# Writing a dense table of expert gates: one-hot matmuls on TensorE against indirect DMAs of summed totals

## The edit

The one-hot matmuls, the transposes of the picks, the scaled one-hots of ACT, the sums from PSUM and the six stores are gone. DVE treats one token block after the other (`block_picks`). For a dense block it then compares every pick with all 128 picks of its token, in 8 pieces of 16 x 128, multiplies by the gates and sums, so that each pick carries the whole gate of its expert for that token (equal picks then write equal totals). POOL writes these totals with 384 indirect DMAs of 128 elements each into `gates_scratch`, which SP has filled with zeros by 16 DMAs between the loads of the `query` tiles. POOL makes the low halves of U tiles 0 to 27 only; from tile 28 on DVE makes them, one after every 17 units of pick work (a unit is one top-16 instruction of 128 elements). The loads of the gated activations start at U tile 122, behind all 384 writes, where before they started at tile 100; ACT's high halves of the first four gated pieces move from tiles 112 to 115 to tiles 126 and 127.

```diff
+KEYS_PER = 4
+EXP_AT = (9, 34, 59, 83)
+UI_BY_GP = 28
+LOW_EVERY = 17
+SPREAD_FROM = 24
+HEAD_ORDER = [(0, h) for h in range(6)] + [(1, 0), (0, 6), (1, 1), (0, 7), (1, 2), (1, 3), (1, 4), (2, 0), (1, 5), (2, 1),
+              (1, 6), (2, 2), (1, 7), (2, 3), (2, 4), (2, 5), (2, 6), (2, 7)]
+SCATTERS = [(tb, h, k) for tb, h in HEAD_ORDER for k in range(TOPK)]
+GATES_AT = 122
...
# SP
-            stream("query", "w_query", 16)
+            sp.wait_ge(S("cum_zero"), 2)
+            for u in range(16):
+                fetch(TILE[f"query{u}"], io["w_query"][u])
+                sp.dma_start(gates_d[:, u * JG:(u + 1) * JG, :], zeros.to_broadcast([P, JG, TD]))\
+                    .then_inc(S("gates_zeroed"), 16)
...
-                if j == SPREAD_AT + TD // 4 // SPREADS + 6:
-                    for k in range(2):
-                        sp.wait_ge(S(f"gates_parked{k}"), 16 * (TD // TG // 2))
+                if j == GATES_AT:
+                    for tb in range(NB - 1):
+                        sp.wait_ge(S(f"scattered{tb}"), 16 * PK)
                     for b in range(NV):
                         gated(b)
...
# PE
-            def spread(n):
-                b = spread_block(n)
-                for k in range(2):
-                    block_free(pe, b + k)
-                    pe.wait_ge(S("shares_ready"), 4 * n + 2 * k + 2)
-                    for q in range(2):
-                        last = mm(bank(b + k)[:, 2 * P * q:2 * P * (q + 1)], hots[n % 3][:, 2 * k + q, :],
-                                  hbg[n % 3][k][:, q, :], True, True)
-                    last.then_inc(PE, 1)
...
# ACT
-                if PK - 16 <= j < PK - 12:
-                    high_of_gated(j - (PK - 16))
+                if j in (PK - 2, PK - 1):
+                    for b in range(2 * (j - PK + 2), 2 * (j - PK + 3)):
+                        high_of_gated(b)
...
# DVE
+            def paced(ins, work):
+
+                beat[0] += work
+                if beat[0] >= LOW_EVERY:
+                    beat[0] -= LOW_EVERY
+                    if ui_low[0] < PK:
+                        low(HALF[TILE[f"ui{ui_low[0]}"]])
+                        ui_low[0] += 1
+                return ins
...
+                if tb < NB - 1:
+                    link(STT(fa, first, float(P), second, ALU.mult, ALU.add))
+                    for c in range(0, P, TOPK):
+                        same, shared = (a.rearrange("p (c k) -> p c k", k=P) for a in (eq, prod))
+                        paced(link(TT(same, fa.unsqueeze(1).to_broadcast([P, TOPK, P]),
+                                      fa[:, c:c + TOPK].unsqueeze(2).to_broadcast([P, TOPK, P]), ALU.is_equal)), 8 * work)
+                        paced(link(TT(shared, same, to.unsqueeze(1).to_broadcast([P, TOPK, P]), ALU.mult)), 9 * work)
+                        paced(link(v.tensor_reduce(second[:, c:c + TOPK], shared, AX, ALU.add)), 8 * work)
+                    link(TS(fb, fa, float(TD), token[:, tb:tb + 1], ALU.mult, ALU.add))
+                    v.tensor_copy(first.bitcast(U32), fb).then_inc(S("picks_ready"), 1)
...
+            for tb in range(NB):
+                block_picks(tb, 1 if tb >= 1 else 0)
+            while ui_low[0] < PK:
+                low(HALF[TILE[f"ui{ui_low[0]}"]])
+                ui_low[0] += 1
...
# POOL
+            def spread(n):
+
+                tb, h, k = SCATTERS[n]
+                c = h * TOPK + k
+                if k == 0:
+                    if h:
+                        gp.wait_ge(S(f"scattered{tb}"), 16 * h * TOPK)
+                    else:
+                        gp.wait_ge(S("picks_ready"), tb + 1)
+                g.indirect_dma_start(out=gates_d.rearrange("p j t -> (p j t)").unsqueeze(1),
+                                     out_offset=bass.IndirectOffsetOnAxis(
+                                         ap=picks[:, tb, c:c + 1].bitcast(U32), axis=0),
+                                     in_=picks[:, tb, P + c:P + c + 1], in_offset=None).then_inc(S(f"scattered{tb}"), 16)
+            done = 0
+            for j in range(UI_BY_GP):
                 low(f"ui{j}")
+                if j == SPREAD_FROM:
+                    gp.wait_ge(S("gates_zeroed"), 16 * 16)
+                if j >= SPREAD_FROM:
+                    for n in range(2):
+                        spread(done)
+                        done += 1
+            for n in range(done, len(SCATTERS)):
+                spread(n)
```

More of the change, by code:

```diff
@@ L43 @@
 NV = 6
-TG = 64
 TD = T - P
@@ L76 @@
 KEYS_FIRST = 4
-SPREAD_AT, SPREADS = 46, 2
-PICKS_AT = (21, 29, 36, 44)
-SPREAD_OF = [[n for n in range(TD // 4) if n // SPREADS == j - SPREAD_AT] for j in range(PK)]
+KEYS_PER = 4
[7 more added lines that the diff above has]
+GATES_AT = 122
 STAGES = []
@@ L199 @@
 for _j in range(PK):
[L200 to L204, removed]
+    _keys = KEYS_PER if KEYS_FIRST + KEYS_PER * _j < 16 else 0
+    stage(f"ui{_j}", ["T"] + ["B"] * _keys, True, lambda k, j=_j: ("sc_ready", KEYS_FIRST + KEYS_PER * j + k + 1))
 for _v in range(PK):
@@ L232 @@
             if _split:
-                _sem = "low_by_gp" if _name.startswith("ui") or _name in FFN_BY_GP else "low_by_ve"
+                _by_gp = _name[:2] == "ui" and int(_name[2:]) < UI_BY_GP or _name in FFN_BY_GP
+                _sem = "low_by_gp" if _by_gp else "low_by_ve"
                 _lows[_sem] = _lows.get(_sem, 0) + 1
@@ L385, in build @@
         mg2s = ar("mg2_hi", B, KD, T, F32R), ar("mg2_lo", B + 4096, KD, T, F32R)
-        pq, scb = ar("pq", B, 16), ar("scb", B + 8192, 4)
+        pq = ar("pq", B, 16)
         tops, topi, topf = (ar(n, B + 10240 + k * 1024, NB, 16 * TOPK) for k, n in
@@ L396, in build @@
         eq, prod = (ar(n, B + 16400 + k * 2048, 1, 2048)[:, 0, :] for k, n in enumerate(("eq", "prod")))
[L397 to L402, removed]
+        zeros = ar("zeros", B + 26128, 1, TD)
         ga4 = ar("ga4", B + 24080, 4)
@@ L426, in build @@
         one_col = sm(2 * HEADS - 1)
-        token = sm(1)
+        token = sm(NB)
         epsc, silu_c = V("eps"), sm(KD)
@@ L461, in upper_here @@
             eng.wait_ge(S("pe_done"), HIGH_DONE[b])
-        def spread_block(n):
-            return BLOCK[f"ui{SPREAD_AT + n // SPREADS}"] + 2 * (n % SPREADS)
         def tile_here(eng, t):
@@ L1022, in key_scores @@
             def key_scores(n):
-                b = BLOCK[f"keys{n}"] if n < KEYS_FIRST else BLOCK[f"ui{n - KEYS_FIRST}"]
+                b = BLOCK[f"keys{n}"] if n < KEYS_FIRST else BLOCK[f"ui{(n - KEYS_FIRST) // KEYS_PER}"] + (n - KEYS_FIRST) % KEYS_PER
                 block_free(pe, b)
@@ L1085, in _ @@
                 expert_in(j)
[L1086 to L1092, removed]
+                for n in range(KEYS_FIRST + KEYS_PER * j, min(KEYS_FIRST + KEYS_PER * (j + 1), 16)):
+                    key_scores(n)
             for v in range(PK):
@@ L1459, in key_copy @@
             def key_copy(n):
-                b = BLOCK[f"keys{n}"] if n < KEYS_FIRST else BLOCK[f"ui{n - KEYS_FIRST}"]
+                b = BLOCK[f"keys{n}"] if n < KEYS_FIRST else \
+                    BLOCK[f"ui{(n - KEYS_FIRST) // KEYS_PER}"] + (n - KEYS_FIRST) % KEYS_PER
                 block_here(act, b)
[L1462 to L1479, removed]
+                A(pq[:, n, :], bank(b), ACT.Copy).then_inc(S("sc_ready"), 1)
             def high_of_gated(b):
@@ L1494, in _ @@
                 high_after(TILE[f"ui{j}"])
[L1495 to L1498, removed]
+                for n in range(KEYS_FIRST + KEYS_PER * j, min(KEYS_FIRST + KEYS_PER * (j + 1), 16)):
+                    key_copy(n)
+                if j in EXP_AT:
+                    act.wait_ge(S("best_ready"), EXP_AT.index(j) + 1)
                     A(bexp, fa, ACT.Exp).then_inc(S("best_exp"), 1)
[L1500 to L1509, removed]
-                if PK - 16 <= j < PK - 12:
-                    high_of_gated(j - (PK - 16))
+                if j in (PK - 2, PK - 1):
+                    for b in range(2 * (j - PK + 2), 2 * (j - PK + 3)):
+                        high_of_gated(b)
             for v in range(PK):
@@ L2119, in _, with top16 @@
             lane_base = [0]
-            def top16(vals, idx, src, w):
+            beat = [0]
+            ui_low = [UI_BY_GP]
+            def paced(ins, work):
[6 more added lines that the diff above has]
+                return ins
+            def top16(vals, idx, src, w, work):
                 go = lanes(ve, S("lane_step"), 4, lane_base[0])
@@ L2123, in top16 @@
                 for j in range(4):
-                    go(v.max(vals[j][:, 0:8], src[j]))
+                    paced(go(v.max(vals[j][:, 0:8], src[j])), work)
                 for j in range(4):
-                    go(v.max_index(idx[j][:, 0:8], vals[j][:, 0:8], src[j]))
+                    paced(go(v.max_index(idx[j][:, 0:8], vals[j][:, 0:8], src[j])), work)
                 for j in range(4):
-                    go(v.match_replace(spare[:, j, 0:w], vals[j][:, 0:8], src[j], NEG))
```

(109 more changed lines are left out.)

## The computation

```python
def peer_ffn(h, w_query, sub_keys, u_tab, v_tab):        # h: 512 tokens x 1024
    q = (h @ w_query).reshape(bsz, seq, 8, 2, 128)
    scores = einsum('blhcd,hckd->blhck', q, sub_keys)    # 16 rows of 128 scores for each token
    s_top, i_top = top_k(scores, 16)
    cand_s = s_top[..., 0, :, None] + s_top[..., 1, None, :]          # 16 x 16 candidates of a head
    cand_i = i_top[..., 0, :, None] * 128 + i_top[..., 1, None, :]
    best_s, pos = top_k(cand_s, 16)
    expert_idx = take_along_axis(cand_i, pos)            # 8 heads x 16 experts
    gates = softmax(best_s)
    # for each token t: out[t] = sum over picked experts of gate * gelu(h[t] . u_tab[e]) * v_tab[e]
```

## The kernel as it stood

| what | before |
|---|---|
| time, median of 3 runs (range) | 3056.66 us (3056.61 to 3058.41) |
| the profiled execution, time and span | 3056.85 us, 3055.0 us |
| PE busy, share of the span | 2985.6 us, 98% |
| DVE, ACT, POOL busy | 2047.8, 1227.6, 745.1 us |
| PE busy in 2100 to 2200 and 2200 to 2300 us (U tiles with one-hot matmuls) | 100.00 and 100.00 us |
| PE busy in 2340 to 2400 us (U tiles alone) | 60.00 us |
| GELU of the first and of the last U tile, start | 1740.9 and 2506.6 us |
| sums of the picks (`picks<-prod`), first and last start | 1850.3 and 1983.1 us |
| POOL's rest of a tile, mean of 170 | 2484 ns |
| load of a 128 x 384 piece of `gates_scratch`, first start | 2357.5 us |

### One profiled run, no edit

The page is one execution under the profiler, slowest core; times in us unless marked ns, Lnnn a source line. Parts: engine busy times, 40 slices in busy tenths (PEclk is TensorE's granted clock), DMA queues, the critical chain, the costliest instruction groups (busy, mean ns, idle before and its releaser), DMA issues.

```text
span 3055.0 us, 37566 instructions
## 1 busy us (share of the span) xinstructions
PE 2985.6 (98%) x13961; PEld 2464.0 (81%) x13961; DVE 2047.8 (67%) x3402; ACT 1227.6 (40%) x2166; POOL 745.1 (24%) x443
## 2 busy tenths in 40 slices
PE   8999999999999989999999999999999999999999
PEld 7877787887877765676767888888888889999999
DVE  6678534357798879945664489957772107888887
ACT  4266232223322332223543333389994223333332
POOL 0000000003304100000000135533334447656651
PEclk9999999999999999999999999999999999999999
DMA  6156435554444455433212334438577458999995
GB/s 219 54 189 224 139 104 207 190 195 152 132 172 172 138 185 203 156 118 108 79 42 80 97 127 138 145 125 234 174 223 218 154 214 287 342 367 376 337 370 211
DMA packets 310392, 564.92 MB, mean 185 GB/s; under 512 B 124345, under 2 KB 164409, under 8 KB 309825
## 3 DMA queue, kind: packets, MB, share of 16 engines
q1 hardware_dynamic: 185376, 460.18, 43.7%
q0 software_dynamic: 22528, 67.19, 5.7%
q10 hardware_dynamic: 102304, 35.13, 4.5%
HBM read 489.51 MB, written 139.98 MB: 206 GB/s over the span
## 4 chain that ended last, share of the span: by engine, by line
PE 87%; DVE 9%; ACT 2%; issue 1%; DMA 0%; POOL 0%; ACTq 0%; DVEq 0%
PE psum L669 87%; DVE psum L1906 1%; DVE wl L1530 1%; ACT wh L1108 1%; DVE trig L1625 0%; DVE yb L1742 0%; DVE trig L1627 0%; DVE trig L1628 0%; DVE trig L1630 0%; DVE trigw L1626 0%; DVE trigw L1629 0%; DVE lb L1733 0%; DVE st L1983 0%; DVE cs L1740 0%; DVE y L1744 0%
## 5 line engine op out<-in xcount | busy, mean ns | idle before, releaser
L669 PE MATMUL psum<-h_hi,wh 128*128 128x512 f32 x2144 | 857.8, 400 | 32.5 <-DVE h_lo L1674 13.2
L2308 POOL TENSOR_TENSOR wl<-ring,wh 128x1024 fp32r<-128x1024 f32 x170 | 422.0, 2484 | 1769.8 <-ACT wh L1108 1769.8
L669 PE MATMUL psum<-h_hi,wl 128*128 128x512 f32 x2144 | 850.0, 396 | 0.0
L669 PE MATMUL psum<-h_lo,wh 128*128 128x512 f32 x2144 | 849.9, 396 | 0.0
L1530 DVE TENSOR_TENSOR wl<-ring,wh 128x1024 fp32r<-128x1024 f32 (+2 forms) x322 | 375.8, 1171 | 548.9 <-ACT wh L1108 548.0
L1108 ACT ACTIVATE wh<-ring 128x1024 fp32r<-128x1024 f32 (+2 forms) x492 | 504.6, 1028 | 572.3 <-PE psum L669 547.9
L669 PEld LDWEIGHTS psum<-h_hi,wh 128*128 128x128 f32 x2144 | 407.0, 190 | 134.0 <-issue 40.9
L669 PEld LDWEIGHTS psum<-h_hi,wl 128*128 128x128 f32 x2144 | 406.3, 190 | 95.5
L669 PEld LDWEIGHTS psum<-h_lo,wh 128*128 128x128 f32 x2144 | 406.9, 190 | 89.1 <-issue 1.7
L669 PE MATMUL psum<-ews_hi,wh 128*128 128x384 f32 x1024 | 347.2, 339 | 0.0
L669 PE MATMUL psum<-ews_lo,wh 128*128 128x384 f32 x1024 | 346.5, 338 | 0.0
(11 more groups left out here) (398 smaller groups left out, 4068.7 us busy)
## 6 DMA issues: line engine op xcount, KB each, us to landing
ring<-tables SPq DMA_DIRECT2D x256, 512.0 KB, 4.3
rows_scratch<-tables SPq DMA_DIRECT2D x128, 512.0 KB, 5.0
acts_scratch<-ga SPq DMA_DIRECT2D x128, 256.0 KB, 2.2
gates_scratch<-stage ACTq DMA_DIRECT2D x6, 4096.0 KB, 21.6
abuf<-acts_scratch SPq DMA_DIRECT2D x128, 192.0 KB, 5.9
gbuf<-gates_scratch SPq DMA_DIRECT2D x128, 192.0 KB, 7.8
ring<-w_up SPq DMA_DIRECT2D x44, 512.0 KB, 3.6
ring<-w_modb SPq DMA_DIRECT2D x32, 512.0 KB, 3.8
```

The source lines that it names most:

```text
L669: return nc.tensor.matmul(out, lhsT, rhs, start=first, stop=last, **kw)
L2308: g.tensor_tensor(wl, slot(WHOLE_OF[e], 0, D), wh.bitcast(F32), ALU.subtract)\
```

## On the chip

New time over old: 1.0057, so slower.

The changed kernel takes 3073.51 us (median of 8 runs, 3071.47 to 3076.97) against 3056.64 us before (3053.66 to 3058.41): ratio 1.0057, 95% interval 1.0046 to 1.0068. It is 0.6% slower. The profiled execution took 3074.7 us, its span is 3072.6 us.

What follows compares the result with a forecast made beforehand. PE was taken to bound the kernel: 3056.7 less 53.5 for the one-hot matmuls, plus 8 for DVE's pace, 7 for POOL's late writes and 5 at the seam, gave 3023 us, range 3003 to 3048.

Steps and rivals of the forecast that it cites:

- PE bounds the stage, and the one-hot matmuls are the gain: PE is busy throughout 2100 to 2300 us, where 384 one-hot matmuls run; removing them gains 53.5 us.
- DVE's pace: With the new totals a tile takes DVE 5.85 us, 0.25 more than PE, for some 60 tiles: 8 us lost.
- The writes end about 20 us behind the tile where the loads of the gates start: POOL's 376 writes after tile 27 take 550 us, tile 122 comes after about 530; late gate loads cost 7 us.
- The seam: Between U and V: first gated pieces are rounded only at tiles 126 and 127, DVE's first V rests behind: 5 us.
- The zero fill: Filling 25 MB with zeros should fit beside the queries; no time was added for it.
- The way to the other side: A scatter costs 1.9 us, not 1.4; writes end 190 us later, PE waits before V: 3200 us; slower had 0.12.

## Review

### Why the prediction was wrong

The forecast was 3023 us, faster; the kernel takes 3073.5 us, slower than the 3056.6 before. The main cause is that POOL's 384 indirect writes of the gate totals end too late, and that SP, which loads for V, stands waiting for them. PE finishes the U tiles at 2461.1 us, the last write starts at 2488.3 us, and PE waits 62.1 us for the first V tile. With half of the writes left out that wait was 4.9 us and the kernel took 3016.8 us.

- *PE bounds the stage, and the one-hot matmuls are the gain: 53.5 us.* The mechanism was right, the size was off. The U tiles end 45.3 us earlier. The 53.5 us were the union of the group's records, 0.139 us for each of 384 matmuls, and consecutive matmuls overlap in the records. What they took shows in the pace: from tile 46 to 94, the stretch with one-hot matmuls, a U tile came every 6.52 us before and every 5.59 us after, which is 44.6 us over 48 tiles, or 0.116 us for each of the eight one-hot matmuls of a tile.
- *DVE's pace costs 8 us.* It cost nothing that shows. DVE was 97 to 99% busy from 1900 to 2200 us, PE was busy for all of it, and apart from the 62.1 us PE's waits for rests of DVE came to 11.2 us, against 11.1 before. This and the step above cancel: 53.5 less 8 is 45.5, and U became 45.3 us shorter. That the U stage as a whole came out as forecast is luck.
- *The writes end about 20 us behind the tile where the loads of the gates start, and that costs 7 us.* This is the step that failed, in two terms.

  First, the rate: a write was put at 1.4 us from one start to the next, and 376 of them at 550 us with the waits for landings. They took 598 us: 1.52 us each (1.21 and 0.30 before it), and 24 us of such waits. The 1.4 us were read off three of POOL's gathers in the kernel before. These three average 1.52 us, and the group of all 128 gathers has 1.18 us, or 1.48 with the 0.30 us before each:

```profile
L2330 POOL DMA_INDIRECT act_s<-acts_scratch,act_of x128 | 150.9, 1179 | 46.7 <-issue 38.7 <-DMA acts_scratch<-ga 8.0
```

So about 30 of the 48 us that were missing could be read before the change (376 times 0.08 us). The reason that a write does not take its 0.97 us is DVE: one that starts during a two-input operation, with more than 0.13 us of it left, ends 0.84 us after it, and over 384 writes that is 94 us. The gathers before show the same: 83 of 128 are longer than 0.95 us, and 81 of these end 0.84 us after a two-input operation of DVE. When the comparison and the product of every piece of the totals were replaced by one-input reductions of the same length, DVE was as busy, the mean write fell from 1214 to 1131 ns, the last one started 35 us earlier, PE's wait fell to 29.7 us and the kernel took 3042.1 us. So the new work on DVE delays the very writes that it feeds.

Second, the price of being late: 20 us were counted as 7. SP takes its work in order and had the V tiles' loads and the last activations' stores behind its wait for the writes, so about 32 us pass from the landing of the last write to the first V matmul, and that is about what U still had to run when SP's wait began (27 us). Nothing is left to hide a delay. SP stood for 56.4 us, and with the 4.9 us of the seam that makes 61.3 of PE's 62.1 us. In the run with the reductions SP stood for 24.1 us, and 24.1 and 4.9 make 29.0 of the 29.7 us. By this the 20 us would have cost about 20 (an estimate). With SP's wait moved from U tile 122 to 126 and nothing else changed, four V tiles are loaded ahead of it; the wait of PE fell to 48.3 us and the time to 3059.3 us.
- *The seam costs 5 us for rounding the first gated pieces late.* Right: with half of the writes PE waited 4.9 us, and DVE's first rests of V (2463.9 us) stood behind the gated pieces there, as forecast. In the changed kernel it is a part of the long wait.
- *The zero fill fits beside the queries.* Right: from 1640 to 1740 us PE was busy for 99.31 of 100 us in both kernels, while the data rate rose from 84 to 210 GB/s.
- *The way to the other side: a write costs 1.9 us, the writes end 190 us later, 3200 us.* The way was the right one, the size far too large: a write took 1.52 us, and 48 us more than planned were enough to make the kernel slower.

The sum as measured: -45.3 for U, +62.1 for the wait, +0.7 for V, together +17.5 us of the 17.6 between the two spans.

The Trainium skill, page "SBUF — State Buffer", section "Who interferes with whom", says that a DVE instruction with two SBUF inputs contends with a GpSimd instruction that reads SBUF, and that a reduction never does on trn2. The traces agree for the indirect write, which takes its 128 offsets and values from SBUF: 2.94 us beside a comparison, 0.96 us beside a reduction. The same section infers that such two-input operations do not hold the generation of a DMA's descriptors. For these indirect writes the measurement differs, a mean of 1214 ns against 1131 ns with 48 two-input operations replaced by reductions, and it decides.

### What to carry to other kernels

Work that leaves the bounding engine must end somewhere on time: before trading matmuls for a serial stream of small DMAs, add up the stream to its last landing, and add what must still be loaded after it. Price a step of the stream by the mean of a whole group, with its idle time, and not by a few lines: 1.4 us read off three lines stood against 1.48 in the group and 1.52 measured. Look, too, at which operations will run beside it. And a queue that takes its work in order should have nothing behind a wait for a late producer that others need earlier: moving SP's wait for the writes behind the loads of four V tiles was worth 14 us here.

### What the hardware showed that was not expected

- An indirect write of 128 single elements, issued by POOL, is held by a two-input operation of DVE that has begun before it, to 0.84 us past that operation's end (119 of the 120 long writes), and not by a reduction of the same length (0.97 us). The writes do not hold DVE in turn: the 16 new products after 1892 us, beside the writes, took 2292 ns each. POOL's own two-input rests do: of the 8 products before 1875 us the four that began inside a rest of POOL took 4.37 us, the other four 2.29.
- A short pause of PE costs more than itself. In the run with half of the writes PE, which had run at 2.4 GHz (granted clock 1.00 from 2440 to 2460 us), paused for 4.9 us at the seam. From 2465 to 2470 us, after the pause, the granted clock was 0.50, the lower level of 1.2 GHz, and 18 matmuls came every 0.32 us instead of 0.18, some 2.7 us more in all (an estimate). The window of that run, columns as above:

```profile
2465.00:2470.00 5.00, 4.85 (x15) 4.85 (x16) 2.84 (x4) 0.00 (x0) 4.21 (x3) 0.50 0.69 216
```
